# Forget gates with both weight halves in one 40-column tile, and an earlier turn of the linear queries and keys

## The chip, the cores and the metric

The kernel runs on one core of one Trainium2 chip. The metric is the device time of one execution in microseconds; three runs stand behind the time shown. Its engines are called here as the profile calls them: PE (TensorE's matmuls) and PEld (its weight loads), DVE (VectorE), ACT (ScalarE), POOL (GpSimd) and SP (SyncE, which issues most of the loads).

## The reference

Four transformer layers over 256 tokens of width 1024: an "even" layer, an "odd" layer and two "hybrid" layers, each a mixer followed by a gated feed-forward part. Two places matter here.

The odd layer's forgetting attention has one forget gate a head, eight in all:

```
p = x @ w_in
log_f = log_sigmoid(p[..., 1536:1544] + forget_b)
cum = cumsum(log_f, axis=1)                      # added to the attention logits
h = p[..., :D_D of the conv part] * sigmoid(...) # GLU, then a causal convolution of 31 taps
```

The hybrid layers' gated linear attention has queries and keys of 256 columns each and a decay that comes from a projection of rank 16:

```
z = g_low @ gla_w_gate_up + gla_b_gate
log_alpha = log_sigmoid(z) / 16
o = gla_chunked(gq, gk, gv, log_alpha)
```

## The kernel before, in words

**Precision by three passes.** Each weight and each activation is split into a high part (rounded to fp32r, the type in which PE streams a column a cycle) and a low part, the rest. A product is high x high, high x low and low x high, summed in PSUM: lines L665, L666 and L667 for the large ones. SP loads a unit of weights (256 KB) into `raw`, ACT writes `w_hi` (L1291), DVE writes `w_lo` (L1694); a ring of 12 units is refilled as PE frees them (`w_used`).

**Order by program.** Each engine has its own written list and works through it strictly in order; semaphores tie the lists together. `feed(n)` on ACT or DVE means "make the weights up to unit n". PE's list for a layer is chunks of 512 input columns, four units each, with a `hook(c, q)` called after unit q of chunk c, in which the small work of the mixers is put between the full passes. Chunks 0 and 1 are taken by token tile: tile 0 of both, then tile 1 of both (`first_chunks`); the hooks are called in tile 1. From chunk 2 on a unit serves both tiles (`joint_chunk`), 12 passes of 512 columns.

**The forget gates** (odd layer). Eight columns of the input weights lie split in `tiny_hi` and `tiny_lo` [128, 8, 8], made once in the even layer (ACT L1405, DVE L1893 in `narrow_low`). In hook (0, 2), `tiny` runs three passes for each of the eight row blocks (L895 to L897) into 8 partitions of a PSUM bank. ACT's list for chunk 1 (`odd_step`) adds the bias (L1414, into `o_f`) and goes on to the log sigmoid (L1438 to L1442).

**What stands around them in DVE's list** for chunk 1: build the diagonal tap weights `o_w` (L1942), gate token tile 0 of the GLU (L1929, L1934), make four `w_lo`, gate token tile 1, then the last two steps of the log sigmoid (L1951, L1955), fills, and the convolution's taps (L1908) in between further `w_lo`. ACT's list takes the chunks' copies out of PSUM (L1376) in the order (chunk 0, tile 0), (1, 0), (0, 1), (1, 1), and calls `odd_step(0)` behind (0, 1). PE's hook (2, 0) turns the first part of the gated tiles (L952, waiting for `o_gated`), hooks (2, 1) and (2, 3) the others (L1144).

**The linear queries and keys** (hybrid layers). ACT copies chunk 0 to `g_pqk`; in hook (1, 1) PE multiplies the rank-16 projection up (L1016, tiles of 32 rows), in hook (1, 3) it turns `g_pqk` in blocks of 64 rows (L869); DVE writes the turned blocks to `g_qkT` (L2037), which the first `level` on PE (hook (2, 1)) reads.

Of the kernel before, what the change touches and what calls it, by code (L numbers as in the profile page):

```python
# [5 lines left out]
ALU = mybir.AluOpType  # L6
ACT = mybir.ActivationFunctionType
AX_X = mybir.AxisListType.X
F32 = mybir.dt.float32
F32R = mybir.dt.float32r  # L10
I32 = mybir.dt.int32

P = 128
D = 1024
SEQ = 256
NT = SEQ // P
KD = D // P
# [37 lines left out]
GATES = 8  # L55

TINY = {1: (0, GATES), 2: (GATES, RANK), 3: (GATES + RANK, RANK)}
# [110 lines left out]
def blocks_kernel(nc, a, out):  # L168
    ctx = ExitStack()
    with ctx:  # L170
        top = [1280]

        def place(name, shape, dt, at=None):
            size = 4
            for n in shape[1:]:
                size *= n
            if at is None:
                at = top[0]
                top[0] += (size + 31) // 32 * 32
            return nc.alloc_sbuf_tensor_at(name, list(shape), dt, offset=at), at  # L180


        w_hi, _ = place("w_hi", [P, N_W, 2 * CH], F32R)
        w_lo, at_wl = place("w_lo", [P, N_W, 2 * CH], F32R)
        raw, _ = place("raw", [P, N_W, 2 * CH], F32, at_wl)

        x, _ = place("x", [P, NT, D], F32)

        a_hi, at_a = place("a_hi", [P, KD, SEQ], F32R)
        a_lo, _ = place("a_lo", [P, KD, SEQ], F32R)  # L190
# [5 lines left out]
        const, _ = place("const", [P, N_CONST], F32)  # L196
        pcol, _ = place("pcol", [P, 4, N_ROWS], F32)
        w_up, _ = place("w_up", [4 * RANK, 2, SEQ], F32)
        tiny_hi, _ = place("tiny_hi", [P, KD, GATES], F32R)
        tiny_lo, _ = place("tiny_lo", [P, KD, GATES], F32R)  # L200
        low_w, _ = place("low_w", [P, KD, 2, 2, RANK], F32R)

        fbias, _ = place("fbias", [GATES, 1], F32)
# [160 lines left out]
        def stage(name, per, layers=None):  # L364
            return Stage(sem(name), per, every if layers is None else layers)
# [30 lines left out]
        e_pooled, e_high, e_low = stage("e_pooled", 1, [0]), stage("e_high", 6, [0]), stage("e_low", 6, [0])  # L396

        o_gated, o_turned, o_padded = stage("o_gated", 3, [1]), stage("o_turned", 3, [1]), stage("o_padded", 1, [1])
        o_fsum, o_fbiased, o_fcum = (stage(n, 1, [1]) for n in ("o_fsum", "o_fbiased", "o_fcum"))
        o_soft = stage("o_soft", 1, [1])  # L400
        cum_kept, cum_spread = sem("cum_kept"), sem("cum_spread")
        o_built, o_edged, o_quad = stage("o_built", 2, [1]), stage("o_edged", 2, [1]), stage("o_quad", 8, [1])
# [257 lines left out]
        def _(pe):  # L660
# [224 lines left out]
                    tr = nc.tensor.transpose(ps[:, bank, P * b:P * (b + 1)], src[:, P * b:P * (b + 1)], ident)  # L885
                tr.then_inc(st.sem, 1)

            def tiny(l, bank, st):

                c0, w = TINY[l]  # L890
                pe.wait_ge(tiny_done, 1)
                o = tb[0:w, bank, 0:SEQ]
                for k in range(KD):
                    wh, wl = tiny_hi[:, k, c0:c0 + w], tiny_lo[:, k, c0:c0 + w]
                    nc.tensor.matmul(o, wh, a_hi[:, k, :], start=(k == 0), stop=False)  # L895
                    nc.tensor.matmul(o, wl, a_hi[:, k, :], start=False, stop=False)
                    mm = nc.tensor.matmul(o, wh, a_lo[:, k, :], start=False, stop=(k == KD - 1))  # L897
                mm.then_inc(st.sem, 1)


# [42 lines left out]

            def odd_hook(c, q):
                if (c, q) == (0, 2):
                    tiny(1, 2, o_fsum)
                if (c, q) == (2, 0):

                    pe.wait_ge(o_gated.sem, o_gated.at(1, 0))
                    for b in range(2):  # L950
                        for t in range(NT):
                            tr = nc.tensor.transpose(tb[:, 0, SEQ * b + P * t:SEQ * b + P * (t + 1)],  # L952
                                                     o_d1[:, t, P * b:P * (b + 1)], ident)
                    tr.then_inc(o_turned.sem, 1)
                if (c, q) == (2, 1):

                    pe.wait_ge(o_gated.sem, o_gated.at(1, 1))
                    pe.wait_ge(o_fbiased.sem, o_fbiased.at(1, 0))
                    turn_quads(2, 0)
                if (c, q) == (2, 3):  # L960

                    pe.wait_ge(o_gated.sem, o_gated.at(1, 2))
                    pe.wait_ge(o_padded.sem, o_padded.at(1, 0))
                    turn_quads(0, 1)
                if (c, q) == (3, 2):

                    pe.wait_ge(o_fbiased.sem, o_fbiased.at(1, 0))
                    pe.wait_ge(a_out, out_at(1, 2, 1))
                    turn_qk(1, 0)
                if (c, q) == (4, 1):  # L970
                    pe.wait_ge(a_out, out_at(1, 3, 1))
                    pe.wait_ge(q_out.sem, q_out.at(1, 1))
                    turn_qk(1, 1)
# [33 lines left out]
            def hyb_hook(l):  # L1007
                def hook(c, q):
                    if (c, q) == (0, 2):
                        low_rank(l, 0, l_sum)  # L1010
                    if (c, q) == (1, 1):

                        pe.wait_ge(l_out.sem, l_out.at(l, 1))
                        for b in range(2):
                            low = slice(2 * RANK * b, 2 * RANK * (b + 1))
                            mm = nc.tensor.matmul(tb[:, 2 + b, 0:SEQ], w_up[low, l - 2, P * b:P * (b + 1)], g_lowT[low, :],  # L1016
                                                  start=True, stop=True)
                        mm.then_inc(z_done.sem, 1)
                    if (c, q) == (1, 3):
                        pe.wait_ge(a_out, out_at(l, 0, 1))  # L1020
                        turn_blocks(0, g_pqk, 0, gqk_turned)
                    if (c, q) in LEVEL_STEP:
                        level(l, LEVEL_STEP.index((c, q)))
                return hook
# [244 lines left out]
        def _(act):  # L1269
# [124 lines left out]
            def even_rest():  # L1394
                for g in range(4):
                    act.wait_ge(e_turned.sem, e_turned.at(0, 1 + g // 2))
                    nc.scalar.activation(h_hi[:, 4 + g, :], tb[:, g // 2, SEQ * (g % 2):SEQ * (g % 2 + 1)], ACT.Copy,
                                         scale=pcol[:, g, R_PSCALE:R_PSCALE + 1]).then_inc(e_high.sem, 1)
                for i in range(2):
                    act.wait_ge(e_dve.sem, e_dve.at(0, 2 + i))  # L1400
                    nc.scalar.activation(h_hi[:, 2 * i:2 * i + 2, :], e_y[:, 2 * i:2 * i + 2, :], ACT.Copy).then_inc(e_high.sem, 1)
                feed(U_C[0])

                act.wait_ge(params_in, PARAMS)
                nc.scalar.activation(tiny_hi[:, :, :], tiny_raw[:, :, 0:GATES], ACT.Copy)  # L1405
                nc.scalar.activation(low_w[:, :, :, 0, :], tiny_raw[:, :, GATES:].rearrange("p k (l r) -> p k l r", l=2),
                                     ACT.Copy).then_inc(tiny_high, 1)
                feed(U_C[0] + 2)


            def odd_step(c, end):
                if c == 1:
                    act.wait_ge(o_fsum.sem, o_fsum.at(1, 0))
                    nc.scalar.activation(o_f[:, 0, :], tb[0:GATES, 2, 0:SEQ], ACT.Identity,  # L1414
                                         bias=fbias[:, 0:1]).then_inc(o_fbiased.sem, 1)
                    log_sigmoid_part(o_f[:, 0], o_f[:, 1], o_f[:, 2], o_f[:, 3], o_fbiased, o_soft, 1)

                    act.wait_ge(o_turned.sem, o_turned.at(1, 0))
                    act.wait_ge(o_gated.sem, o_gated.at(1, 2))
                    nc.scalar.activation(o_pad[:, :, PADT:], by_block(4), ACT.Copy).then_inc(o_padded.sem, 1)  # L1420
                    spread_quads(0, 2)
                    act.wait_ge(o_fcum.sem, o_fcum.at(1, 0))
                    act.dma_start(cum_rows, o_f[:, 1, :]).then_inc(cum_kept, 16)
                if c == 3:
                    q_part(1)
                feed(end)
                if c == 1:
                    act.wait_ge(cum_kept, 16)
                    act.dma_start(o_bias[:, :, P:3 * P], cum_rows.partition_broadcast(P)).then_inc(cum_spread, 16)
                if c == 2:  # L1430
                    spread_quads(1, 0)
                if c == 3:
                    k_part(1)
# [252 lines left out]
        def _(dve):  # L1686
            chain = Chain(dve, dve_step)
            fed = [0]
            V = nc.vector
# [199 lines left out]
            def narrow_low():  # L1889
                dve.wait_ge(tiny_high, 1)  # L1890
                V.tensor_tensor(low_w[:, :, :, 1, :], tiny_raw[:, :, GATES:].rearrange("p k (l r) -> p k l r", l=2),
                                low_w[:, :, :, 0, :].bitcast(F32), ALU.subtract)
                V.tensor_tensor(tiny_lo[:, :, :], tiny_raw[:, :, 0:GATES], tiny_hi[:, :, :].bitcast(F32), ALU.subtract).then_inc(tiny_done, 1)  # L1893


            taps = [(k, b) for k in range(TAPS) for b in range(2)]
# [38 lines left out]

            def odd_step(c, end):
                if c == 1:
                    dve.wait_ge(quads_in, 16)
                    dve.wait_ge(const_in, 16 * 2)
                    eye = const[:, C_EYE:C_EYE + 32].unsqueeze(1).broadcast_to([P, 4 * QUADS, 32])  # L1940
# [442 lines left out]
```

## Time and profile before

| | |
|---|---|
| median of 3 runs | 1154.09 us (1153.79 to 1154.13) |
| span of the profiled execution | 1151.8 us |
| what the median has beyond that span | 2.3 us |
| PE busy | 1140.5 us, 99% of the span |
| DVE, ACT busy | 787.3 us (68%), 602.4 us (52%) |

The span goes from the first to the last instruction of one profiled execution; for that execution the profile gives no time beyond it. Matmuls are pipelined and their ends are modelled, so for PE the distance from one start to the next says more than the duration. Times in the timeline are microseconds from the span's start.

### The profile page before, as it was taken

Reading aid. Unit: us, or ns where it says so; the run is one execution under the profiler, and the core shown is the slowest. Engines: PE = TensorE matmul, PEld = TensorE weight load, DVE = VectorE, ACT = ScalarE, POOL = GpSimd, SP = SyncE. Lnnn points to the kernel's source line nnn. Section 1 sums busy time; section 2 is a strip of 40 time slices with the busy share of each in tenths; the row PEclk is TensorE's granted clock in tenths of the full one; section 3 lists DMA queues with packets and bytes.
Section 4 is the critical chain, followed back from the end, with each engine's and each line's share of the span. In section 5 each row is a group of like instructions: output and inputs, shape, how many; then the busy total and the mean of one; then the engine's idle time right before and its main releaser. Section 6 shows DMA issues by size and latency. Waiting matters only on the chain.

```text
span 1151.8 us, 18804 instructions
## 1 busy us (share of the span) xinstructions
PE 1140.5 (99%) x7018; PEld 932.6 (81%) x7018; DVE 787.3 (68%) x1166; ACT 602.4 (52%) x893; POOL 44.5 (4%) x71
## 2 busy tenths in 40 slices
PE   9999999999999999999999999999999999999998
PEld 7987888888868888888777788888887778888886
DVE  6798665558897865554789777556466977765641
ACT  5455544525964554442557665445356576554530
POOL 0120000000000000000100100000000010000000
PEclk9999999999999999999999999999999999999999
DMA  9756877645724687764576168777548524977650
GB/s 335 233 189 216 270 220 217 208 155 185 247 91 146 209 267 218 214 215 147 176 245 201 40 197 289 221 214 221 164 148 275 165 93 147 290 211 219 215 168 37
DMA packets 189066, 228.03 MB, mean 198 GB/s; under 512 B 16497, under 2 KB 132889, under 8 KB 188992
## 3 DMA queue, kind: packets, MB, share of 16 engines
q1 hardware_dynamic: 183600, 215.10, 59.2%
q10 hardware_dynamic: 5040, 11.64, 3.0%
q8 instruction: 47, 0.77, 0.3%
q0 software_dynamic: 352, 0.30, 0.2%
q14 instruction: 27, 0.22, 0.1%
HBM read 212.29 MB, written 1.06 MB: 185 GB/s over the span
## 4 chain that ended last, share of the span: by engine, by line
PE 48%; DVE 2%; ACT 0%; issue 0%; POOL 0%; POOLq 0%; DVEq 0%; ACTq 0%
PE ps L665 15%; PE ps L667 15%; PE ps L666 15%; DVE w_lo L1694 1%; PE ps L1055 1%; PE ps L1112 1%; PE ps L1137 0%; PE ps L859 0%; PE ps L1085 0%; PE ps L1104 0%; PE ps L1101 0%; DVE nbuf L2018 0%; PE ps L1084 0%; PE ps L878 0%; ACT w_hi L1291 0%
## 5 line engine op out<-in xcount | busy, mean ns | idle before, releaser
L1694 DVE TENSOR_TENSOR w_lo<-raw,w_hi 128x1024 fp32r<-128x1024 f32 x377 | 447.6, 1221 | 116.1 <-ACT w_hi L1291 112.7
L1291 ACT ACTIVATE w_hi<-raw 128x1024 fp32r<-128x1024 f32 x377 | 383.2, 1056 | 150.0 <-DMA raw<-w_down 34.0
L665 PE MATMUL ps<-w_hi,a_hi 128*128 128x512 f32 x991 | 390.3, 394 | 1.3 <-DVE a_lo L1717 0.7
L667 PE MATMUL ps<-w_hi,a_lo 128*128 128x512 f32 x991 | 386.0, 389 | 0.0
L666 PE MATMUL ps<-w_lo,a_hi 128*128 128x512 f32 x991 | 385.8, 389 | 0.0
L665 PEld LDWEIGHTS ps<-w_hi,a_hi 128*128 128x128 f32 x991 | 186.0, 188 | 42.9 <-DVE a_lo L1717 1.8
L667 PEld LDWEIGHTS ps<-w_hi,a_lo 128*128 128x128 f32 x991 | 186.0, 188 | 39.5
L666 PEld LDWEIGHTS ps<-w_lo,a_hi 128*128 128x128 f32 x991 | 186.1, 188 | 37.2
L665 PE MATMUL ps<-w_hi,h_hi 128*128 128x512 f32 x480 | 188.4, 392 | 0.5 <-DVE h_lo L2200 0.4
L667 PE MATMUL ps<-w_hi,h_lo 128*128 128x512 f32 x480 | 186.9, 389 | 0.0
L666 PE MATMUL ps<-w_lo,h_hi 128*128 128x512 f32 x480 | 186.8, 389 | 0.0
L2209 DVE TENSOR_TENSOR glu<-silu,ps 128x256 f32<-128x256 f32 x88 | 36.7, 419 | 122.5 <-ACT silu L1595 122.5
L1595 ACT ACTIVATE silu<-ps 128x256 f32<-128x256 f32 x88 | 33.8, 384 | 159.4 <-PE ps L667 159.4
L665 PEld LDWEIGHTS ps<-w_hi,h_hi 128*128 128x128 f32 x480 | 90.1, 188 | 20.0 <-DVE h_lo L2200 1.0
L667 PEld LDWEIGHTS ps<-w_hi,h_lo 128*128 128x128 f32 x480 | 90.1, 188 | 19.0
L666 PEld LDWEIGHTS ps<-w_lo,h_hi 128*128 128x128 f32 x480 | 90.1, 188 | 18.4
L1301 ACT ACTIVATE a_hi<-ps 128x512 fp32r<-128x512 f32 x28 | 15.3, 596 | 42.9 <-PE ps L859 42.8
L1602 ACT ACTIVATE h_hi<-moved 128x512 f32 (+1 forms) x44 | 27.5, 626 | 13.0 <-DMA moved<-turned 11.0
L2215 DVE STREAM_TRANSPOSE turned<-glu 128x256 f32<-128x256 f32 x88 | 34.1, 422 | 0.1
L2224 DVE TENSOR_TENSOR h_lo<-moved,h_hi 128x512 f32 (+1 forms) x44 | 30.2, 686 | 2.4 <-ACT h_hi L1602 1.9
L1501 ACT ACTIVATE g_e<-g_z 128x512 f32<-128x512 f32 x16 | 10.1, 632 | 36.0 <-DVE g_z L2078 36.0
L713 PE MATMUL ps<-a_hi,w_hi 128*128 128x256 f32 x96 | 27.6, 287 | 0.0
(229 smaller groups left out, 778.9 us busy)
## 6 DMA issues: line engine op xcount, KB each, us to landing
raw<-ffn_w_in SPq DMA_DIRECT2D x176, 256.0 KB, 3.9
raw<-w_in SPq DMA_DIRECT2D x96, 256.0 KB, 3.8
raw<-ffn_w_out SPq DMA_DIRECT2D x88, 256.0 KB, 3.1
raw<-w_gate SPq DMA_DIRECT2D x88, 256.0 KB, 3.4
raw<-w_up SPq DMA_DIRECT2D x88, 256.0 KB, 4.0
raw<-w_down SPq DMA_DIRECT2D x88, 256.0 KB, 3.3
moved<-turned SPq DMA_DIRECT2D x176, 64.0 KB, 2.6
raw<-od_w_in SPq DMA_DIRECT2D x40, 256.0 KB, 3.6
```

The source lines that it names most:

```text
L665: nc.tensor.matmul(ps[:, bank, :], hi, wh, start=first, stop=False)
L666: nc.tensor.matmul(ps[:, bank, :], hi, wl, start=False, stop=False)
L667: return nc.tensor.matmul(ps[:, bank, :], lo, wh, start=False, stop=last)
L713: nc.tensor.matmul(o, wh, a_hi[:, k, :], start=(k == 0), stop=False)
L1291: nc.scalar.activation(w_hi[:, v.slot, :], raw[:, v.slot, :], ACT.Copy).then_inc(w_high, 1)
L1301: nc.scalar.activation(as_groups(a_hi[:, 4 * h:4 * h + 4, P * t:P * (t + 1)]), by_group(2 * h), ACT.Copy).then_inc(x_high.sem, 1)
L1595: nc.scalar.activation(silu[:, FFN_BUF[r], t, :], ps[:, ffn_bank(c, r, t), 0:FC], ACT.Silu).then_inc(silu_done, 1)
L1602: nc.scalar.activation(dst, src, ACT.Copy).then_inc(h_high.sem, 1)
L1694: V.tensor_tensor(w_lo[:, v.slot, :], raw[:, v.slot, :], w_hi[:, v.slot, :].bitcast(F32), ALU.subtract).then_inc(w_low, 1)
L2209: V.tensor_tensor(glu[:, FFN_BUF[r], t, :], silu[:, FFN_BUF[r], t, :], ps[:, ffn_bank(c, r, t), FC:2 * FC], ALU.mult).then_inc(glu_done, 1)
L2215: ins = V.transpose(turned[:, r, :, :, t, :].rearrange("p q b j -> p b q j"), glu[:, FFN_BUF[r], t, :])
L2224: V.tensor_tensor(lo, src, hi.bitcast(F32), ALU.subtract).then_inc(h_low.sem, 1)
```

## The change

The two halves of the forget gates' weights go into one tile, `gate_w` [128, 8, 40]: the high part in columns 0 to 7, the low part in 32 to 39, and zeros between. Each row block then takes two passes instead of three (all 40 columns by the high and by the low activations), so that the low part's product arrives in PSUM partitions 32 to 39; low x low is now included too. ACT adds the bias to the lower rows (now in `odd_step(0)`), and DVE adds the upper rows to that at the head of its list for chunk 1, before the tap weights.

In the hybrid layers the turn of `g_pqk` moves from hook (1, 3) to hook (1, 1), right behind the up product.

```diff
-        tiny_hi, _ = place("tiny_hi", [P, KD, GATES], F32R)
-        tiny_lo, _ = place("tiny_lo", [P, KD, GATES], F32R)
+        gate_w, _ = place("gate_w", [P, KD, 32 + GATES], F32R)
...
-            def tiny(l, bank, st):
+            def forget_gates(bank, st):
-                c0, w = TINY[l]
                 pe.wait_ge(tiny_done, 1)
-                o = tb[0:w, bank, 0:SEQ]
+                o = tb[0:32 + GATES, bank, 0:SEQ]
                 for k in range(KD):
-                    wh, wl = tiny_hi[:, k, c0:c0 + w], tiny_lo[:, k, c0:c0 + w]
-                    nc.tensor.matmul(o, wh, a_hi[:, k, :], start=(k == 0), stop=False)
-                    nc.tensor.matmul(o, wl, a_hi[:, k, :], start=False, stop=False)
-                    mm = nc.tensor.matmul(o, wh, a_lo[:, k, :], start=False, stop=(k == KD - 1))
+                    nc.tensor.matmul(o, gate_w[:, k, :], a_hi[:, k, :], start=(k == 0), stop=False)
+                    mm = nc.tensor.matmul(o, gate_w[:, k, :], a_lo[:, k, :], start=False, stop=(k == KD - 1))
                 mm.then_inc(st.sem, 1)
...
                         mm.then_inc(z_done.sem, 1)
-                    if (c, q) == (1, 3):
                         pe.wait_ge(a_out, out_at(l, 0, 1))
                         turn_blocks(0, g_pqk, 0, gqk_turned)
...
             def odd_step(c, end):          # ScalarE
+                if c == 0:
+                    act.wait_ge(o_fsum.sem, o_fsum.at(1, 0))
+                    nc.scalar.activation(o_f[:, 0, :], tb[32:32 + GATES, 2, 0:SEQ], ACT.Identity,
+                                         bias=fbias[:, 0:1]).then_inc(o_flow.sem, 1)
                 if c == 1:
-                    act.wait_ge(o_fsum.sem, o_fsum.at(1, 0))
-                    nc.scalar.activation(o_f[:, 0, :], tb[0:GATES, 2, 0:SEQ], ACT.Identity,
-                                         bias=fbias[:, 0:1]).then_inc(o_fbiased.sem, 1)
                     log_sigmoid_part(o_f[:, 0], o_f[:, 1], o_f[:, 2], o_f[:, 3], o_fbiased, o_soft, 1)
...
-                V.tensor_tensor(tiny_lo[:, :, :], tiny_raw[:, :, 0:GATES], tiny_hi[:, :, :].bitcast(F32), ALU.subtract).then_inc(tiny_done, 1)
+                V.memset(gate_w[:, :, GATES:32].bitcast(F32), 0.0)
+                V.tensor_tensor(gate_w[:, :, 32:32 + GATES], tiny_raw[:, :, 0:GATES], gate_w[:, :, 0:GATES].bitcast(F32),
+                                ALU.subtract).then_inc(tiny_done, 1)
...
             def odd_step(c, end):          # VectorE
                 if c == 1:
+                    dve.wait_ge(o_flow.sem, o_flow.at(1, 0))
+                    V.tensor_tensor(o_f[:, 0, :], tb[0:GATES, 2, 0:SEQ], o_f[:, 0, :], ALU.add).then_inc(o_fbiased.sem, 1)
                     dve.wait_ge(quads_in, 16)
                     dve.wait_ge(const_in, 16 * 2)
                     eye = const[:, C_EYE:C_EYE + 32].unsqueeze(1).broadcast_to([P, 4 * QUADS, 32])
```

## Rows read from the trace of the kernel before

**Rows 1.** The page: PE's busy time, and the granted clock in 40 slices.
```profile
PE 1140.5 (99%) x7018; PEld 932.6 (81%) x7018; DVE 787.3 (68%) x1166; ACT 602.4 (52%) x893; POOL 44.5 (4%) x71
...
PEclk9999999999999999999999999999999999999999
```

**Rows 2.** Waits of PE, whole kernel: us in total, times, longest us.
```profile
PE ps L859 <- DVE nbuf L1811: 0.9, 2, 0.7
...
PE ps L1101 <- DVE stat L2143: 0.5, 2, 0.3
```

**Rows 3.** Timeline of PE, forget gates: start us, duration us; 23 passes between.
```profile
277.94 0.28 PE L895 MATMUL ps<-a_hi,tiny_hi 128*8 128x256 f32 x1
...
280.75 0.40 PE L665 MATMUL ps<-w_hi,a_hi 128*128 128x512 f32 x1
```

**Rows 4.** By line, passes of 256 columns: duration ns min/median/max, first and last start.
```profile
L907 PE MATMUL ps<-a_hi,low_w x16: 276/278/283, 568.0 to 867.0; 128*32 128x256 f32 x16
...
L713 PE MATMUL ps<-a_hi,w_hi x96: 277/283/467, 19.8 to 57.1; 128*128 128x256 f32 x96
```

**Rows 5.** Timeline of ACT, odd layer, chunks 0 and 1.
```profile
280.98 1.06 ACT L1291 ACTIVATE w_hi<-raw 128x1024 fp32r<-128x1024 f32 x1 [1.01 <-DMA raw<-od_w_in]
282.32 0.60 ACT L1376 ACTIVATE o_d<-ps 128x512 f32<-128x512 f32 x1 [0.28 <-PE ps L667]
...
288.25 0.45 ACT L1414 ACTIVATE o_f<-ps,fbias 8x256 f32<-8x256 f32 x1
```

**Rows 6.** Timeline of DVE, odd layer, its list for chunk 1.
```profile
278.85 2.35 DVE L1942 TENSOR_TENSOR o_w<-const,quads 128x1024 f32<-128x1024 f32 x2
...
282.66 3.49 DVE L1694 TENSOR_TENSOR w_lo<-raw,w_hi 128x1024 fp32r<-128x1024 f32 x3
286.74 1.23 DVE L1694 TENSOR_TENSOR w_lo<-raw,w_hi 128x1024 fp32r<-128x1024 f32 x1 [0.59 <-ACT w_hi L1291]
288.39 0.43 DVE L1929 TENSOR_TENSOR o_d<-o_d,o_d 128x256 f32<-128x256 f32 x1 [0.42 <-ACT o_d L1376]
...
292.64 0.41 DVE L1951 SCALAR_TENSOR_TENSOR o_f<-o_f 8x256 f32<-8x256 f32 x1 [2.63 <-ACT o_f L1442]
```

**Rows 7.** Timeline of PE, odd layer, hook (2, 0).
```profile
290.29 0.60 PE L952 MATMUL ps<-const,o_d 128*128 128x128 f32 x4
```

**Rows 8.** Timeline of DVE, odd layer: a fill of 60 values a partition.
```profile
293.73 0.11 DVE L1958 MEMSET o_pad<- 128x60 f32 x1
```

**Rows 9.** Timeline of DVE, even layer: the step behind the narrow weights' split.
```profile
67.91 2.36 DVE L1694 TENSOR_TENSOR w_lo<-raw,w_hi 128x1024 fp32r<-128x1024 f32 x2 [0.39 <-ACT w_hi L1291]
```

**Rows 10.** Timeline of PE, first hybrid layer: the up product between full passes.
```profile
573.79 0.39 PE L667 MATMUL ps<-w_hi,a_lo 128*128 128x512 f32 x1
574.11 0.70 PE L1016 MATMUL ps<-g_lowT,w_up 32*128 32x256 f32 x4
574.74 0.50 PE L665 MATMUL ps<-w_hi,a_hi 128*128 128x512 f32 x1
575.08 0.40 PE L666 MATMUL ps<-w_lo,a_hi 128*128 128x512 f32 x1
```

**Rows 11.** Timeline of PE, first hybrid layer: the turn between full passes.
```profile
577.14 0.39 PE L666 MATMUL ps<-w_lo,a_hi 128*128 128x512 f32 x1
577.36 0.39 PE L667 MATMUL ps<-w_hi,a_lo 128*128 128x512 f32 x1
577.68 0.71 PE L869 MATMUL ps<-const,g_pqk 64*128 64x64 f32 x16
578.33 0.50 PE L665 MATMUL ps<-w_hi,a_hi 128*128 128x512 f32 x1
578.66 0.40 PE L666 MATMUL ps<-w_lo,a_hi 128*128 128x512 f32 x1
```

**Rows 12.** Timeline of PE, the kernel's start: passes over zeros.
```profile
1.31 2.93 PE L727 MATMUL ps<-nbuf 128*128 128x256 f32 x6 [1.31 <-DVE nbuf L2226]
...
4.58 1.03 PE L727 MATMUL ps<-nbuf 128*128 128x256 f32 x4
```

More of the change, by code:

```diff
@@ L398, in blocks_kernel @@
         o_gated, o_turned, o_padded = stage("o_gated", 3, [1]), stage("o_turned", 3, [1]), stage("o_padded", 1, [1])
-        o_fsum, o_fbiased, o_fcum = (stage(n, 1, [1]) for n in ("o_fsum", "o_fbiased", "o_fcum"))
+        o_fsum, o_flow, o_fbiased, o_fcum = (stage(n, 1, [1]) for n in ("o_fsum", "o_flow", "o_fbiased", "o_fcum"))
         o_soft = stage("o_soft", 1, [1])
@@ L945, in odd_hook @@
                 if (c, q) == (0, 2):
-                    tiny(1, 2, o_fsum)
+                    forget_gates(2, o_fsum)
                 if (c, q) == (2, 0):
@@ L1404, in even_rest @@
                 act.wait_ge(params_in, PARAMS)
-                nc.scalar.activation(tiny_hi[:, :, :], tiny_raw[:, :, 0:GATES], ACT.Copy)
+                nc.scalar.activation(gate_w[:, :, 0:GATES], tiny_raw[:, :, 0:GATES], ACT.Copy)
                 nc.scalar.activation(low_w[:, :, :, 0, :], tiny_raw[:, :, GATES:].rearrange("p k (l r) -> p k l r", l=2),
```

## The prediction

> **What bounds the kernel now.** I read the page's busy shares first: PE is busy for 99% of the span, and the granted clock reads 9 in all 40 slices [rows 1]. So time is won by shortening the row of instructions that PE issues, and lost wherever PE is made to wait. Next came the list of PE's waits: the longest after the kernel's start are two at a layer's start, 0.9 us together, and two in the odd layer for VectorE's attention logits, 0.5 us together [rows 2]. Every other engine works in PE's shadow there, and the question for each moved instruction is how much of that shadow is left. Last I read the timeline of PE, ScalarE and VectorE around the two places that the diff touches.
>
> **Forget gates: passes.** Before, 24 passes of 256 columns with 8 weight columns run from 277.94 to 280.75, when the next full pass begins: 0.117 us each [rows 3]. After there are 16 passes, with 40 weight columns. The trace has no pass with 40, but it has the same 256 columns with 32 weight columns (278 ns median) and with 128 (283 ns) [rows 4], beside the 0.28 us of those with 8 [rows 3]. So the width costs nothing up to 32, and at most 5 ns a pass at 128. I take 0.117: eight passes less give 0.94 us; with 5 ns more on each of the 16 it is 0.86, the other bound. PE does not wait here, so this comes off the time as long as nothing behind it is late.
>
> **Forget gates: the sum of the two halves.** This is where something is late. The bias step moves on ScalarE from chunk 1 to chunk 0 (0.45 us [rows 5], off the later stretch), and VectorE gets a new first step in its part for chunk 1: wait for that result, then add the other half. VectorE comes there at 278.85 and before went straight on to build the tap weights o_w [rows 6]. ScalarE, in its own order, does the bias step only behind the copy of chunk 0's second tile. That copy began at 282.32, 0.28 us after ScalarE was free, waiting for PE [rows 5]. PE's 0.94 us take this wait away, but not the w_hi step before it, which waits until 280.98 for a load that was issued before the forget passes began and does not move [rows 5]. So the copy starts near 282.0, takes 0.60, and the bias step behind it 0.45 [rows 5]; with the little that steps of one engine overlap it ends near 282.95. VectorE sits still for 4.1 us, then adds 8x256 values: 0.41 us by the nearest row, the 8x256 step at 292.64 [rows 6]. It starts o_w at about 283.4, 4.5 us late.
>
> What is queued behind it: o_w, the first tile's gating, four w_lo steps, the second tile's gating. From o_w to the first w_lo took 282.66 less 278.85, 3.8 us; the four w_lo take 3.49 and 1.23, less some overlap, 4.6 us [rows 6]. The two pauses that VectorE had in this stretch, 0.59 and 0.42 us [rows 6], are swallowed. The second tile's gating then starts at 283.4 + 3.8 + 4.6 = 291.8 and its first part, which took 0.43, ends near 292.2; before, it ended at 288.82 [rows 6].
>
> Who waits for that: PE, in the hook behind chunk 2's first unit, which turns exactly that result. It ran at 290.29 [rows 7], 1.5 us behind the gating, without a wait. With the shorter forget passes PE comes at 289.35, and now waits until 292.2: a stall of 2.85 us. The hook runs 1.9 us later than before. So the odd layer loses 2.85 and wins 0.94: **+1.9 us**. If the add and the w_lo steps are at the short end of their rows it is +1.6, at the long end +2.2.
>
> I looked for a second stall and for a refund behind it. The next hook comes a unit later, 12 passes of 0.227 or 2.7 us, in which VectorE does the two gating steps that it needs. VectorE's log-sigmoid step was waiting 2.63 us for ScalarE at 292.64 [rows 6], so of its 4.5 us about 0.8 are left there, and its convolution then waits for PE's hook anyway: both engines go on about 1.9 us late together. The four w_lo steps are for chunk 3, behind all 48 passes of chunk 2, or 10.9 us. PE's two attention waits of 0.5 us in all [rows 2] are for VectorE, which is as late as PE, so they give nothing back. No wait of this layer hangs on a fixed hour; the loads start when PE frees a slot. I count no refund.
>
> The zero fill of the 24 columns between the halves is a new VectorE step in the even layer: 192 values a partition, against 0.11 us for 60 [rows 8], so 0.11 to 0.35 us. Behind it VectorE had 0.39 us of pause before the next w_lo [rows 9], which covers it; without that cover it would be 0.35 us late in a stretch where PE waits for nothing. I take 0.
>
> **The turn of the linear queries and keys,** once in each of two layers. Nothing is added or removed; two short blocks become neighbours. The block of the up product costs from one full pass at 573.79 to the second after it at 575.08, 1.29 us [rows 10]; the turning block 577.36 to 578.66, 1.30 us [rows 11]. Each holds two bare steps, the distance of two full passes in a row (577.36 less 577.14, 0.22, or 0.227 as a mean over a unit). A block pays on entry (0.32 from the pass before instead of 0.227: 0.09 of emptying the array) and on exit (the first full pass has its weights uncovered: 0.34 instead of 0.227, 0.11). Joined, one reads: entry 0.32, the product with its way out 0.63 [rows 10], the turn with its way out 0.65, the first full pass 0.34 [rows 11]: 1.94 us with two bare steps in it. Apart, the two blocks take 2.59 with four bare steps, so 2.14 for the same work: 0.20 us a layer less. This takes the change from 32 rows to 64 at the join as dear as any other change of tile. If it costs nothing there, 0.09 more: 0.29. I take 0.20, as every change of rows in these blocks is paid: **-0.4 us** for two layers, -0.6 as the other bound.
>
> The Trainium skill, "TensorEngine Tiling (Array Packing)", section "Tiling Modes", says that a change of the tiling mode, and not only of the tile, empties TensorE. The trace agrees where it shows one (0.32 instead of 0.227 [rows 10, 11]); by that rule the join is not free, and the sum is 0.4 and not 0.6.
>
> Does the turn come in time, and does anyone win by it? Its input is ready: the up product already waits for a ScalarE step that comes behind the one that writes it. VectorE, which reads the turned blocks, was just finishing four w_lo steps when the turn ended, so it starts no earlier. The levels behind it follow PE: VectorE's second level waits for PE, so both move together by 0.2.
>
> **The sum.** +1.9 - 0.4 = +1.5 us. The page gives the profiled execution's span, 1151.8 us; the median of the runs, 1154.09, lies 2.3 above it, and I leave what lies around the span alone: **1155.6 us**, +0.13%. That is inside 0.2% (2.3 us), about what a measurement of this kernel can tell from no change.
>
> **The rivals.**
>
> *The clock falls in the stall: slower.* At the start PE waits 1.31 us and then runs six 256-column passes in 2.93 us; later four take 1.03 [rows 12]. The first stand about 0.45 apart and the later ones half of that: the lower level, 1.2 GHz, for some 2.9 us, though the page prints the full clock there. After that no wait of PE is above 0.7 us [rows 2], and no slice shows the lower level [rows 1]. The stall of 2.85 us is longer than any of them. If PE comes back from it at 1.2 GHz and stays there as long as at the start, half of 2.9 us is lost, 1.45 more: 1157.0 us, +0.25%. It decides at the first full passes behind the hook: 0.43 apart instead of 0.227. Nothing in the trace shows a pause of this length, for or against.
> The Trainium skill, "TensorE: Matmul & The Clock Gate", section "Why this matters for your kernels", warns against idle gaps between bursts of matmuls because they bring the clock back to its low level; no run here shows yet whether this gap is one.
>
> *No stall: a small win.* If VectorE does not lose its place, because ScalarE's bias step comes earlier than I read or the gating is not late, the passes and the turn are all: -0.94 - 0.4 = -1.35: 1152.7 us. Against it speaks that both orders are fixed in the program.
>
> *The join saves nothing.* If the turn's first weights wait for the product's end and the way in is paid again in full, the 0.4 is gone: 1156.0 us.
>
> **How the numbers follow.** The stall as counted: 0.60, with its own range 1155.1 to 1156.3. The clock falls: 0.15. No stall: 0.15. The join saves nothing: 0.10. The range leaves out most of the no-stall case and a little beyond the clock case: 1153.0 to 1157.2. Faster by over 0.2% needs 2.3 us, more than both wins together, unless a win in the odd layer's logits comes on top: 0.05. Slower by over 0.2% is the clock case and the long end of the stall: 0.22. The rest, 0.73, is within.
>
> **What would show it.** In the profile after: 16 forget passes 0.117 apart; VectorE idle for about 4 us before the add, released by ScalarE's o_f; PE idle for 2 to 3 us before the hook that turns o_d, released by VectorE; full passes 0.227 apart right behind it (the clock case: 0.43); in both later layers the up product and the turn in one block of about 1.94 us, and 0.2 us less from the layer's start to its second level. I am wrong if VectorE's pause is under 2 us, if PE waits at no hook in chunk 2, or if the lateness is given back before the odd layer ends.

## The result, and the profile after

The changed kernel takes 1157.24 us as a median of 11 runs (1155.48 to 1157.60) beside 1154.02 for the kernel before on the same chips (11 runs, 1153.63 to 1154.79): a ratio of 1.0024, 95% interval 1.0016 to 1.0032. It is 3.2 us slower. The case that I held likeliest gave 1155.6; the one that came is the rival in which the clock falls, at 1157.0. The profiled execution took 1157.45, with a span of 1155.6.

The waits of PE have a new first line, the one forecast; the wait for the logits stays as it was [rows 2].

```profile
PE ps L948 <- DVE o_d L1927: 2.9, 1, 2.9
...
PE ps L1096 <- DVE stat L2143: 0.5, 2, 0.3
```

The timeline of PE at the forget gates [rows 3]: 16 passes from 278.55 to 280.41, 0.116 us each.

```profile
278.55 0.28 PE L892 MATMUL ps<-a_hi,gate_w 128*40 128x256 f32 x1
...
280.41 0.40 PE L664 MATMUL ps<-w_hi,a_hi 128*128 128x512 f32 x1
```

They began 0.61 us later than before and were followed by the next full pass 0.34 us earlier: 0.95 us won. All but 0.04 of the 0.61 came about in the first 12 us of this execution: of the passes over zeros at its start, the four that took 1.03 us [rows 12] take 1.84 here. At the forget gates the profiles of the experiments below lie 0.2 to 0.8 us behind that of before too, so that one was at the short end; a median over many executions does not hang on it.

The timeline of ScalarE [rows 5]: w_hi, the copy of chunk 0's second tile, then the bias step.

```profile
281.82 1.06 ACT L1286 ACTIVATE w_hi<-raw 128x1024 fp32r<-128x1024 f32 x1 [1.27 <-DMA raw<-od_w_in]
282.79 0.58 ACT L1371 ACTIVATE o_d<-ps 128x512 f32<-128x512 f32 x1
283.39 0.47 ACT L1409 ACTIVATE o_f<-ps,fbias 8x256 f32<-8x256 f32 x1
```

The timeline of VectorE [rows 6]: idle for 4.37 us, then the add, the tap weights, four w_lo in a row, and the second tile's gating.

```profile
283.89 0.41 DVE L1937 TENSOR_TENSOR o_f<-ps,o_f 8x256 f32<-8x256 f32 x1 [4.37 <-ACT o_f L1409]
284.23 2.34 DVE L1942 TENSOR_TENSOR o_w<-const,quads 128x1024 f32<-128x1024 f32 x2
...
288.04 4.61 DVE L1690 TENSOR_TENSOR w_lo<-raw,w_hi 128x1024 fp32r<-128x1024 f32 x4
292.58 0.41 DVE L1927 TENSOR_TENSOR o_d<-o_d,o_d 128x256 f32<-128x256 f32 x1
...
294.12 0.41 DVE L1951 SCALAR_TENSOR_TENSOR o_f<-o_f 8x256 f32<-8x256 f32 x1
```

The gating of tile 1 begins at 292.58 instead of 288.39. PE waits for it in hook (2, 0) [rows 7]:

```profile
289.74 0.39 PE L666 MATMUL ps<-w_hi,a_lo 128*128 128x512 f32 x1
293.04 0.97 PE L948 MATMUL ps<-const,o_d 128*128 128x128 f32 x4 [2.91 <-DVE o_d L1927]
293.66 0.78 PE L664 MATMUL ps<-w_hi,a_hi 128*128 128x512 f32 x1
294.23 0.63 PE L665 MATMUL ps<-w_lo,a_hi 128*128 128x512 f32 x1
294.66 0.63 PE L666 MATMUL ps<-w_hi,a_lo 128*128 128x512 f32 x1
...
296.37 0.53 PE L664 MATMUL ps<-w_hi,a_hi 128*128 128x512 f32 x1
296.74 0.39 PE L665 MATMUL ps<-w_lo,a_hi 128*128 128x512 f32 x1
296.96 0.40 PE L666 MATMUL ps<-w_hi,a_lo 128*128 128x512 f32 x1
...
297.89 1.03 PE L1139 MATMUL ps<-const,o_rep 128*128 128x128 f32 x8
```

The four turns take 0.97 us instead of 0.60, and full passes stand 0.43 apart until 296.4, then 0.23 again. The table by stretch says why. Behind a stretch and its length stand the busy us and the instructions of PE, PEld, DVE, ACT and POOL; the last columns are the granted clock, the DMA share and GB/s:

```profile
290.00:293.00 3.00, 0.13 (x1) 0.00 (x0) 3.00 (x5) 1.77 (x3) 0.00 (x0) 1.00 0.98 362
293.00:296.50 3.50, 3.46 (x11) 2.88 (x12) 2.90 (x10) 0.60 (x1) 0.00 (x0) 0.53 0.35 133
296.50:300.00 3.50, 3.50 (x21) 3.00 (x20) 0.97 (x3) 1.01 (x2) 0.00 (x0) 0.98 0.22 69
```

Behind the pause the granted clock is 0.53, the lower level (1.2 GHz), for some 3.4 us. A slice of the page is 29 us long and still prints 9: such a fall is seen only in a narrow stretch. The mean clock of the execution, 0.998 here, is a weaker sign, for the clock also falls behind PE's last pass, where no pass is left to be slowed. The same table for the kernel before, and for the kernel below that has the add between the tap weights and the gating, whose last passes end near 1146.1 and 1145.8:

```profile
1146.10:1151.10 5.00, 0.00 (x0) 0.00 (x0) 2.11 (x3) 0.69 (x2) 0.86 (x2) 1.00 0.27 105
1151.20:1151.80 0.60, 0.00 (x0) 0.00 (x0) 0.00 (x0) 0.00 (x0) 0.00 (x0) 0.50 0.00 0
```

```profile
1147.90:1151.40 3.50, 0.00 (x0) 0.00 (x0) 1.17 (x2) 0.00 (x0) 0.00 (x0) 0.50 0.39 150
```

The second has a mean of 0.998 too, with the full clock behind its hook, and single runs of the kernel before have 0.998 to 1.000. A mean of 0.997 is more than this end can give: from the last pass to the end of the span it is 5.7 us in every profile, and half the clock for all of them leaves 0.9975. In the kernel before, the hook after this one started at:

```profile
293.48 1.03 PE L1144 MATMUL ps<-const,o_rep 128*128 128x128 f32 x8
```

So hook (2, 0) is 2.75 us late and hook (2, 1) 4.41: the slow passes cost 1.66.

The up product and the turn in the first hybrid layer [rows 10, 11]:

```profile
578.20 0.39 PE L666 MATMUL ps<-w_hi,a_lo 128*128 128x512 f32 x1
578.52 0.70 PE L1012 MATMUL ps<-g_lowT,w_up 32*128 32x256 f32 x4
579.15 0.71 PE L868 MATMUL ps<-const,g_pqk 64*128 64x64 f32 x16
579.80 0.50 PE L664 MATMUL ps<-w_hi,a_hi 128*128 128x512 f32 x1
580.13 0.40 PE L665 MATMUL ps<-w_lo,a_hi 128*128 128x512 f32 x1
```

One block of 1.93 us; the same work took 2.14. The turn starts 0.63 us behind the product, just as the full pass did [rows 10], so the change from 32 to 64 rows costs what the one from 32 to 128 did.

And in the even layer the zero fill takes 0.22 us (two steps overlap by 0.08), with 0.23 of VectorE's pause left behind it [rows 9]:

```profile
68.42 0.22 DVE L1889 MEMSET gate_w<- 128x192 f32 x1
...
68.95 1.23 DVE L1690 TENSOR_TENSOR w_lo<-raw,w_hi 128x1024 fp32r<-128x1024 f32 x1 [0.23 <-ACT w_hi L1286]
```

Along PE's line the difference of the two profiles is thus: start +0.61, passes -0.95, the pause +3.09 (from -0.34 to +2.75), slow passes +1.66, two joined blocks -0.42: +3.99, of which the spans show 3.8 (0.2 is not placed). Without the start it is 3.4, beside 3.2 between the medians.

### The profile page after: what moved, and what is told of

It reads as the page before. It is cut to its first block, busy times and chain, and to the rows that moved or that the text cites. A ratio compares the mean times of both kernels' runs of the same rounds, so it can differ in the third digit from the quotient of the medians.

```text
span 1155.6 us, 18790 instructions
## 1 busy us (share of the span) xinstructions
PE 1141.6 (99%) x7010; PEld 934.6 (81%) x7010; DVE 788.0 (68%) x1168; ACT 602.4 (52%) x893; POOL 44.0 (4%) x71
## 4 chain that ended last, share of the span: by engine, by line
PE 48%; DVE 2%; ACT 0%; issue 0%; POOL 0%; POOLq 0%; DVEq 0%; ACTq 0%
PE ps L664 15%; PE ps L666 14%; PE ps L665 14%; DVE w_lo L1690 1%; PE ps L1050 1%; PE ps L1107 1%; PE ps L1132 0%; PE ps L858 0%; PE ps L1080 0%; PE ps L1099 0%; PE ps L1096 0%; DVE nbuf L2018 0%; PE ps L1079 0%; PE ps L877 0%; ACT w_hi L1286 0%
```

## The experiments

All are compared with the kernel before on the same chip: 1154.05 us (30 runs) for the first four, 1154.10 (27 runs) for the other three. A line of a diff shows what differs from the changed kernel, except in the second.

**The forget gates alone.**

```diff
                         mm.then_inc(z_done.sem, 1)
+                    if (c, q) == (1, 3):
                         pe.wait_ge(a_out, out_at(l, 0, 1))
                         turn_blocks(0, g_pqk, 0, gqk_turned)
```

> The forget gates as changed, the turn of the linear queries and keys put back to hook (1, 3). Theory (stall and clock): the trace after shows -0.92 us for the passes, +3.08 for PE's wait before the hook that turns o_d, and +1.66 for passes at the lower clock behind it; the turn's -0.45 is missing, so about +3.7 us against the kernel before, with PE's wait of 2.9 us and the lower clock still there. Rival (the earlier turn delays something): without it the time falls back towards the kernel before, +2 us or less.

Measured: 1157.73 (8 runs, 1155.87 to 1158.49), ratio 1.0027 (1.0017 to 1.0038), 3.7 us more; PE waits 2.9 us in the same place. All of the loss is the gates'.

**The turn alone,** in the kernel before:

```diff
                         mm.then_inc(z_done.sem, 1)
-                    if (c, q) == (1, 3):
                         pe.wait_ge(a_out, out_at(l, 0, 1))
```

> The kernel before with only the turn moved behind the up product. Theory: 0.20 to 0.25 us a layer less, -0.45 us in all, no new wait of PE, one block of about 1.95 us in place of two of 1.29. Rival (the join saves nothing or the levels behind it wait): 0 or slower, and PE waits at a level.

Measured: 1153.73 (11 runs), ratio 0.9998 (0.9989 to 1.0007): 0.3 us less by the medians, which the interval can't tell from nothing. No wait of PE is new. The timeline of PE shows the size better, one block of 1.93 us from the full pass ahead to the second behind:

```profile
573.96 0.39 PE L667 MATMUL ps<-w_hi,a_lo 128*128 128x512 f32 x1
574.28 0.70 PE L1016 MATMUL ps<-g_lowT,w_up 32*128 32x256 f32 x4
574.91 0.71 PE L869 MATMUL ps<-const,g_pqk 64*128 64x64 f32 x16
...
575.89 0.39 PE L666 MATMUL ps<-w_lo,a_hi 128*128 128x512 f32 x1
```

**The add behind the first tile's gating.**

```diff
-                    dve.wait_ge(o_flow.sem, o_flow.at(1, 0))
-                    V.tensor_tensor(o_f[:, 0, :], tb[0:GATES, 2, 0:SEQ], o_f[:, 0, :], ALU.add).then_inc(o_fbiased.sem, 1)
                     dve.wait_ge(quads_in, 16)
...
                         gate(t)
+                        if t == 0:
+                            dve.wait_ge(o_flow.sem, o_flow.at(1, 0))
+                            V.tensor_tensor(o_f[:, 0, :], tb[0:GATES, 2, 0:SEQ], o_f[:, 0, :], ALU.add).then_inc(o_fbiased.sem, 1)
                         feed(end - 4)
```

> The changed kernel with VectorE's wait and add put behind the gating of token tile 0 instead of ahead of the tap weights; nothing else moved. Theory (the place of the wait): VectorE reaches it when ScalarE's result is almost there, waits under 0.5 us, the gating of tile 1 ends before PE's hook, PE does not wait there and the clock stays at the full level: -0.92 - 0.45, about -1.4 us against the kernel before, -4.6 against the changed one. Rival (the 40-column passes or the wider tile cost the time): +2 us or more stays.

Measured: 1152.82 (11 runs, 1152.51 to 1153.58), ratio 0.9989 (0.9980 to 0.9998): 1.2 us less than before, 4.4 less than the changed kernel. VectorE's timeline has 0.59 us of waiting in place of 4.37 (under 0.5 was expected), and gating that is done when PE comes:

```profile
283.48 0.41 DVE L1948 TENSOR_TENSOR o_f<-ps,o_f 8x256 f32<-8x256 f32 x1 [0.59 <-ACT o_f L1409]
...
288.36 0.41 DVE L1927 TENSOR_TENSOR o_d<-o_d,o_d 128x256 f32<-128x256 f32 x1
```

PE's hook, in its timeline, carries no wait and stands right behind the passes:

```profile
289.31 0.40 PE L666 MATMUL ps<-w_hi,a_lo 128*128 128x512 f32 x1
289.55 0.60 PE L948 MATMUL ps<-const,o_d 128*128 128x128 f32 x4
```

The passes and the wider tile are what they were in the changed kernel, so they cost nothing; the place of the wait in VectorE's list cost it all. This is the fastest of the versions.

**The pause filled.** The stall stays, but PE works in it.

```diff
                 if (c, q) == (2, 0):
 
+                    for i in range(26):
+                        nc.tensor.matmul(tb[0:32 + GATES, 1, 0:SEQ], gate_w[:, i % KD, :], a_hi[:, i % KD, :],
+                                         start=True, stop=True)
                     pe.wait_ge(o_gated.sem, o_gated.at(1, 0))
```

> The changed kernel with 26 extra passes of 256 columns (0.117 us each, 3.0 us, into an unused bank; their result is not used) on PE just before it waits for the gating: VectorE's lateness stays, but PE is not idle in it. Theory (the pause brings the clock down): no lower clock behind the hook, so the 1.66 us are gone: about +1.6 us against the kernel before. Rival (the lower clock comes from something else, or costs nothing): +3.2 us as in the changed kernel.

Measured: 1156.04 (11 runs, 1155.48 to 1156.40), ratio 1.0016 (1.0007 to 1.0025): 2.0 us more than before instead of 3.2. The timeline of PE has the hook as late as in the changed kernel, and the table by stretch the full clock behind it:

```profile
293.08 0.66 PE L951 MATMUL ps<-const,o_d 128*128 128x128 f32 x4
```

```profile
290.00:293.00 3.00, 3.00 (x27) 2.85 (x25) 3.00 (x5) 1.78 (x3) 0.00 (x0) 1.00 1.04 382
293.00:296.50 3.50, 3.50 (x20) 2.87 (x19) 2.94 (x11) 0.60 (x1) 0.00 (x0) 1.00 0.34 129
```

More work on PE made the kernel 1.2 us faster by the medians. The intervals of the two ratios overlap, but the profile places the gain: the next hook, which starts at 296.34, is 3.26 us behind this one, where it was 3.19 in the kernel before and 4.85 in the changed one, and all 11 runs have a mean clock of 0.999 or 1.000. The lower clock therefore comes from PE's idleness and not from its lateness, and the remaining 2.0 us are the lateness less what both changes win.

**The add between the tap weights and the gating.** The two lines of the add stand ahead of `for t in range(NT):`.

> The changed kernel with VectorE's wait and add put between the tap weights and the gating of tile 0. Theory: VectorE comes 2.3 us later to the wait, so it waits under 2 us instead of 4.4; of its lateness about 1 us reaches the gating of tile 1; PE waits there 0.5 us (0 to 1), the clock stays at the full level: -0.92 + 0.5 - 0.45, about -0.9 us against the kernel before. Rival (any wait for this result costs the whole 3 us or the clock): +2 us or more.

Measured: 1153.36 (11 runs), ratio 0.9994 (0.9985 to 1.0003), 0.7 us less than before by the medians, which the interval can't tell from nothing. The timelines have VectorE waiting 1.97 us and PE 0.52:

```profile
283.54 0.41 DVE L1944 TENSOR_TENSOR o_f<-ps,o_f 8x256 f32<-8x256 f32 x1 [1.97 <-ACT o_f L1409]
```

```profile
290.42 0.66 PE L948 MATMUL ps<-const,o_d 128*128 128x128 f32 x4 [0.52 <-DVE o_d L1927]
```

A wait of 2 us on VectorE costs half a microsecond of PE's time, one of 4.4 costs 3. The cover is about 1.5 us: 1.0 of pauses in VectorE's list, and 0.5 of slack ahead of PE's hook (1.5 in the kernel before, less the 0.95 by which PE now comes earlier). The wait and the add of 0.34 behind it make 2.3 us here and 4.7 in the changed kernel, and only what exceeds the cover counts.

**Shorter pauses.** The filled kernel with 9 and with 17 extra passes (`range(9)`, `range(17)`): PE is late by the same, and idle for less.

> As the kernel with the stall filled, with 9 extra passes instead of 26, so that PE is idle for about 2.0 us of the 3.0 before the hook; VectorE is as late as there, so without the clock the time is the same, +2.0 us against the kernel before. If a pause of 2 us brings the clock down as well: about +3.2 us, with full passes 0.43 us apart behind the hook. I lean to no fall (0.6).

Measured: 1155.95 (11 runs, 1155.41 to 1158.33), ratio 1.0018 (1.0009 to 1.0027). The median says that the clock stayed up, but the profiled execution (1157.37) has it down behind a pause of 1.82 us:

```profile
292.88 0.93 PE L951 MATMUL ps<-const,o_d 128*128 128x128 f32 x4 [1.82 <-DVE o_d L1930]
293.46 0.78 PE L664 MATMUL ps<-w_hi,a_hi 128*128 128x512 f32 x1
294.03 0.63 PE L665 MATMUL ps<-w_lo,a_hi 128*128 128x512 f32 x1
294.46 0.63 PE L666 MATMUL ps<-w_hi,a_lo 128*128 128x512 f32 x1
```

Three of its runs, 1157.37 to 1158.33, have a mean clock of 0.997 to 0.998; the other eight, 1155.41 to 1156.60, have 0.999 or 1.000. My expectation was one or the other, with a lean to no fall; it is both, by the run.

> As the kernel with the stall filled, with 17 extra passes, so that PE is idle for about 1.1 us before the hook. No fall of the clock expected: +2.0 us against the kernel before, passes 0.227 us apart behind the hook; if even this pause brings the clock down, +3.2 us.

Measured: 1155.94 (11 runs, 1155.49 to 1156.92), ratio 1.0017 (1.0008 to 1.0026); the pause is 0.72 us, no run is under 0.999, and the turns behind it take 0.66 us, as in the filled kernel.

```profile
292.68 0.66 PE L951 MATMUL ps<-const,o_d 128*128 128x128 f32 x4 [0.72 <-DVE o_d L1930]
```

## Why the prediction was right and where it failed

- **Passes, -0.94:** -0.95. A pass with 40 weight columns takes what one with 8 did. Right.
- **VectorE's wait and what is queued behind it:** right in every link, a little short in size. The wait was 4.37 us and not 4.1: the w_hi step ahead of the copy began at 281.82, 0.23 later than my 280.98 with the 0.61 of the start added, and the copy and the bias step took 1.1 instead of 0.95. PE's stall was 2.91 for 2.85, and the hook 2.14 us late (2.75 less 0.61) for 1.9. Where the pause is filled the medians give +2.0 with the joined blocks' win in it, for the +1.5 of the forecast.
- **No refund:** right. PE's waits for the logits are the same 0.5 us, and hook (2, 1)'s lateness is still there at the first hybrid layer: its up product starts at 578.52 instead of 574.11, 4.41 late.
- **The zero fill, 0:** hidden, as said.
- **The joined blocks, 0.20 a layer:** 0.21. The Trainium skill's rule in "TensorEngine Tiling (Array Packing)", section "Tiling Modes", that a change of the tiling mode drains TensorE, agrees with this trace: 0.63 us from product to turn, as from product to full pass.
- **The clock: the step that failed.** I put the case at 0.15 because nothing in the trace showed a pause of this length, for or against, and forecast the stall without it. The clock is down behind the pause in most runs of the changed kernel: seven of the 11 have a mean clock of 0.997, and one of the three with 0.998 is the profiled run. The other two, at 1156.90 and 1157.32, count as fallen by their times; the eleventh, at 1155.48, has 0.999. With the gates alone seven of eight have 0.997. The rival's price was near: 1.45 forecast from 2.9 us at the lower level, 1.66 measured with 3.4 us at it. With it the sum, 1157.0, is 0.2 from the median, which lies at the upper end of my range. That it is so near has some luck in it: the stall and the price were each 0.2 short, and 0.2 of what the profiles show is not in the medians. An absence of evidence was read as evidence: a trace in which PE never pauses for 2 us between two passes can't say what such a pause costs, and the two cases deserved even chances at the least. Nor was the trace silent: its last 0.6 us, behind 5 us without a pass, have the granted clock at 0.50, as shown above. The Trainium skill's advice in "TensorE: Matmul & The Clock Gate", section "Why this matters for your kernels", to leave no idle gaps between bursts of matmuls, named the effect; the runs agree, with a granted clock of 0.53 behind 2.91 us of idleness.
- **Within 0.2% or not:** the 0.73 for "within 0.2%" went with the likeliest case. Measured is +0.24% with an interval from 0.16 to 0.32, so the bound itself lies inside it.

What stays open: what settles, from run to run, whether a pause of 1.8 us brings the clock down; and the 0.2 us that the spans do not show.

## What to carry to other kernels

On an engine that works through a fixed list, a wait delays all that is queued behind it, and costs what exceeds the slack of those who wait for that. Before placing one, find when its event comes and put it just there: three places of the same two lines gave 1157.2, 1153.4 and 1152.8 us. And where a dense matmul engine is made to pause, price the pause twice, once for its length and once for the clock behind it; extra passes in the pause, whose result nobody uses, can buy the second part back.

## What the runs showed of the hardware

TensorE's granted clock fell after pauses of 2.9 us in 10 of 11 runs (8 by the clock, two by their times) and in 7 of 8, after one of 1.8 us in 3 of 11, and after one of 0.7 us in none of 11. In the profile of the changed kernel it then stayed at the lower level for 3.4 us of dense passes, at a cost of 1.66 us. It falls behind the last pass as well, so that a mean clock of 0.998 alone does not show a fall that costs time. The width of the weights was free: 256-column passes with 8, 32 and 40 weight columns all stand 0.117 us apart.
